# Stage between two expert parts as products of parts, its twelve dilated heads one by one

### What does this kernel compute?

```python
k_sh, v_sh = x @ w_k_shared, x @ w_v_shared          # 12 heads of 64
proj = x @ w_in_b                                    # 12 query heads, 4 memory query heads
# dilated_branch, for each of three (window, dilation) pairs of 4 heads:
s = where(valid, q @ k.T * ATT_SCALE - slope * distance, -inf)
m = max(s, -1); p = exp(s - m); l = sum(p, -1)
o = (p / l) @ v
lse = m + log(l)
# dilated_mixture: the three branches of one output head
wts = softmax(stack(lses, 0), 0)
mix = sum(wts[..., None] * O, 0)
mo = memory_attention(qm, mk, mv)                    # 4 heads
att = concatenate([mix, mo], -1) @ w_out_b
x = layer_norm(ALPHA * x + att, ln1_g, ln1_b)
expert, gate = route(x, w_router, b_router)          # 2 of 16 experts for each token
x = layer_norm(ALPHA * x + moe_ffn(x, expert, gate, w_gate, w_up, w_down), ln2_g, ln2_b)
```

### Which lines change?

In stage B the tokens, the weight blocks and the concatenated outputs are split into parts, and its projections are products of parts; its ring has five slots, and three buffers hold high parts. The memory heads' scores and softmax stand among the projections. The twelve dilated heads go one by one: the score of head h + 3, softmax of head h + 3, exponentials of head h + 2, the turn of head h and the values of head h - 1 stand side by side, with value blocks after heads 2 and 5. The exponentials are turned as they are, without a factor, and the three branches go to PSUM banks of their own. TensorE spreads the factors over 64 partitions, ScalarE copies them, and VectorE multiplies the three sums by them and adds the products. In stage A the first memory block is multiplied before the tokens of x are turned, its load no longer waits for the memory's, and the second layer's memory blocks stand between the gating steps; one of them stood at the end of the stage.

```diff
-        RING_OF = {"A": RAW, "moe0": EXPERT_SLOTS, "B": SLOTS, "moe1": EXPERT_SLOTS, "two": RAW}
+        RING_OF = {"A": RAW, "moe0": EXPERT_SLOTS, "B": RAW, "moe1": EXPERT_SLOTS, "two": RAW}
 ...
+        B_X_L, B_CAT_L = view(0, KC, SEQ, of=W_parts), view(11776, 4, SEQ, of=W_parts)
+        DIL_P = view(5632, 4, T, SEQ)
+        DIL_BIAS = [view(lo, T, SEQ) for lo in (2560, 3072, *range(7680, 9728, 512), *range(18432, 21504, 512))]
+        DIL_RATES = view(7680, 3, 2 * SEQ)
+        DIL_FACTOR = tiny(T, DIL_HEADS)
+        B_Y = [SBUFF[:, 0], PTR[:, 0], SBUFF[:, 1], PTR[:, 1]]
 ...
-            pe.e.wait_ge(s_load["x"], 16)
-            pe.to_channels(X, KC)
             mem, x = (MEM_H, MEM_L), (XH, X_L)
             pe_chan(mem, 0)
+            pe.e.wait_ge(s_load["x"], 16)
+            entry = pe.pieces.n
+            pe.to_channels(X, KC)
             pe_tok(mem)
             for i in range(2 * SG // BLK):
-                pe_tok(x, None if i else KC // 2)
+                pe_tok(x, None if i else entry)
 ...
+            pe_chan(mem)
             pe.e.wait_ge(s_free[(q_piece) % BANKS], pe.read_out(q_piece))
             pe_scores(MH, mem_q, mem_k(0))
-            pe_chan(mem)
 ...
+            pe_tok(mem)
             pe_values(MH, PRB, mem_v(0), lambda h: h, True, True)
 ...
-            pe_tok(mem)
 ...
+            v.e.wait_ge(s_load["gb"], 32)
+            v_norm(UG[:, :, SG:2 * SG], SG, LN_EPS, GB[:, 0, 0:SG], GB[:, 1, 0:SG])[-1].then_inc(s_v2p, 1)
+            v_part_low()
+            v.skip()
             v_scores(MH, PRB)
             nc.vector.reciprocal(RCP[:, 0:4, :], LSUM[:, 0:4, :])
-            v.e.wait_ge(s_load["gb"], 32)
-            v_norm(UG[:, :, SG:2 * SG], SG, LN_EPS, GB[:, 0, 0:SG], GB[:, 1, 0:SG])[-1].then_inc(s_v2p, 1)
             v_gb_free()
-            v_normalise_now = lambda: v_normalise(MH, PRB, RCP)
-            v_normalise_now()
-            v.skip()
 ...
+            sp.blocks(a["w_mem_k"][0], 0, MEM_W)
             sp.e.wait_ge(s_load["mem"], 16)
-            sp.blocks(a["w_mem_k"][0], 0, MEM_W)
             sp.blocks(a["w_mem_v"][0], 0, MEM_W)
 ...
+        v_block_at = {2: 1, 5: 2}
 ...
-            pe.gemm_chan(XT, lambda k: chunk_ready(entry, k))
-            for _ in range(6):
-                pe.gemm_chan(XT)
-            for n in range(4):
+            x = (XH, B_X_L)
+            pe_chan(x, entry)
+            for _ in range(4):
+                pe_chan(x)
+            q_piece = pe.pieces.n - 2
+            pe.e.wait_ge(s_free[q_piece % BANKS], pe.read_out(q_piece))
+            pe_scores(MH, mem_q, mem_k(1))
+            for _ in range(2):
+                pe_chan(x)
+            for n in range(2):
                 pe.e.wait_ge(s_free[(pe.pieces.n - 1 - n) % BANKS], pe.read_out(pe.pieces.n - 1 - n))
-            for heads in DTHIRDS:
-                pe_scores(heads, lambda h: QT[rows_of(h), h // 2, :], lambda h: KT[rows_of(h), h // 2, :])
-                pe.gemm_tok(XT)
-            pe_values(DHEADS, PRB, lambda h, jt: VV[:, jt, h * HD:(h + 1) * HD], lambda h: h % DIL_OUT, True, True)
-            pe_scores(MH, mem_q, mem_k(1), first_inc=s_room)
-            pe_values(MH, PRB, mem_v(1), lambda h: h, True, True)
-            pe.e.wait_ge(s_acc_free, pe.c["accf"].peek())
+            def score(h):
+                pe_scores([h], lambda h: QT[rows_of(h), h // 2, :], lambda h: KT[rows_of(h), h // 2, :])
+            def turned(h):
+                pe.e.wait_ge(s_exp, pe.c["exp"].next())
+                pe.transposes([(jt * SEQ + t * P, DIL_P[:, h % 4, t, jt * P:(jt + 1) * P], P, P)
+                               for jt in range(T) for t in range(T)])
+                return pe.pieces.n - 1
+            def values(h, n):
+                pe.e.wait_ge(s_free[n % BANKS], pe.read_out(n))
+                o = h % DIL_OUT
+                for jt in range(T):
+                    last = pe.mm(ps[rows_of(o), 4 + h // DIL_OUT, o // 2 * SEQ:(o // 2 + 1) * SEQ],
+                                 VV[:, jt, h * HD:(h + 1) * HD], PTR[:, h % 2, jt, :], start=(jt == 0), stop=(jt == T - 1))
+                return last
+            for h in range(3):
+                score(h)
+            pe_tok(x)
+            pe.e.wait_ge(s_acc_free, pe.c["accf"].next())
+            v_pieces = [pe.pieces.n - 1]
+            for h in range(DIL_HEADS):
+                n = turned(h)
+                if h:
+                    if (h - 1) % DIL_OUT == 0:
+                        done = v_pieces[(h - 1) // DIL_OUT]
+                        pe.e.wait_ge(s_free[done % BANKS], pe.read_out(done))
+                    values(h - 1, held)
+                held = n
+                if h + 3 < DIL_HEADS:
+                    score(h + 3)
+                if h in v_block_at:
+                    pe_tok(x)
+                    v_pieces.append(pe.pieces.n - 1)
+            values(DIL_HEADS - 1, held).then_inc(s_acc_full, 1)
+            pe_values(MH[:2], PRB, mem_v(1), lambda h: h, False, False, 7)
+            pe.e.wait_ge(s_factors, 1)
+            for d in range(3):
+                b = pe.take()
+                pe.e.wait_ge(s_free[b], pe.emptied())
+                for o in range(DIL_OUT):
+                    h = d * DIL_OUT + o
+                    for t in range(T):
+                        last = pe.mm(ps[rows_of(o), b, o // 2 * SEQ + t * P:o // 2 * SEQ + (t + 1) * P],
+                                     DIL_FACTOR[:, t, h:h + 1].broadcast_to([P, HD]), ident, start=True, stop=True)
+                        if d == 0 and o == 0 and t == 0:
+                            last.then_inc(s_room, 1)
+                last.then_inc(s_full[b], 1)
+            pe_values(MH[2:], PRB, mem_v(1), lambda h: h, False, True, 7)
+            pe.e.wait_ge(s_acc_free, pe.c["accf"].value(pe.c["accf"].n + 2))
             for i in range(2):
-                slot = None
+                w = pe_parts(2 * BLK)
                 for j in range(2):
-                    slot = pe.gemm_tok(CAT, kc=4, col=j * BLK, width=2 * BLK, slot=slot)
+                    b = pe.take()
+                    pe.e.wait_ge(s_free[b], pe.emptied())
+                    for t in range(T):
+                        for k in range(4):
+                            last = products(ps[:, b, t * BLK:(t + 1) * BLK],
+                                            [z[:, k, t * P:(t + 1) * P] for z in (CAT_H, B_CAT_L)],
+                                            [z[:, k, j * BLK:(j + 1) * BLK] for z in w], k == 0, k == 3)
+                    last.then_inc(s_full[b], 1)
 ...
-            copy_channels(s, 0, XT, KC, norm_col("ln2_g", 0), norm_col("ln2_b", 0))
-            for dst in [QT[:, 0:2], QT[:, 2:4], QT[:, 4:6], QM, KT[:, 0:2], KT[:, 2:4], KT[:, 4:6]]:
-                copy_piece(s, dst)
+            s_part_high()
+            gain, bias = norm_col("ln2_g", 0), norm_col("ln2_b", 0)
+            for i in (1, 0, 3, 2):
+                y = B_Y[i]
+                if i % 2:
+                    s.skip(2)
+                    b, full = (s.pieces.n - 1) % BANKS, s.filled()
+                    s.e.wait_ge(s_full[b], full)
+                    for j in range(2):
+                        c = 2 * i + j
+                        nc.scalar.activation(y[:, j, :], ps[:, b, j * SEQ:(j + 1) * SEQ], ACT.Identity,
+                                             scale=gain[:, c:c + 1], bias=bias[:, c:c + 1])
+                    s.sync()
+                else:
+                    s.e.wait_ge(s_v2a, s.c["v2a"].next())
+                    nc.scalar.activation(flat(XH[:, 2 * i:2 * i + 2, :]), flat(y), ACT.Copy).then_inc(s_a2v, 1)
+                    nc.scalar.activation(flat(XH[:, 2 * i + 2:2 * i + 4, :]), flat(B_Y[i + 1]), ACT.Copy).then_inc(s_a2v, 1)
+            s_part_high()
+            s_part_high()
+            copy_piece(s, QT[:, 0:2])
+            s_part_high()
+            copy_piece(s, QT[:, 2:4])
+            s_part_high()
+            copy_piece(s, QT[:, 4:6])
             s_load_gb(a["ln1_g"][1], a["ln1_b"][1], D)
-            for i, heads in enumerate(DTHIRDS):
-                s_scores(heads, PRB, True)
-                copy_piece(s, VV[:, :, i * BLK:(i + 1) * BLK])
+            s_part_high()
+            copy_piece(s, QM)
+            s_part_high()
+            copy_piece(s, KT[:, 0:2])
+            s_scores(MH, PRB)
+            s_part_high()
+            copy_piece(s, KT[:, 2:4])
+            s_part_high()
+            copy_piece(s, KT[:, 4:6])
+            s.skip(3)
+            def exponential(h):
+                s.e.wait_ge(s_v2a, s.c["v2a"].next())
+                for t in range(T):
+                    last = nc.scalar.activation(DIL_P[:, h % 4, t, :], SBUFF[:, h % 2, t, :], ACT.Exp, bias=NMX[:, h, t:t + 1],
+                                                accum_out=LSUM[:, h, t:t + 1])
+                last.then_inc(s_exp, 1)
+            exponential(0)
+            exponential(1)
+            copy_piece(s, VV[:, :, 0:BLK])
```

(188 more changed lines are left out.)

1 line of the change is left out of this document (removed).

### What did one profiled run look like?

One profiled execution on the slowest core, in us unless ns is written; L12 is line 12 of the kernel. 1 busy time (PEld: TensorE's weight loads), 2 busy tenths in 40 slices (PEclk: granted clock), 3 DMA queues, 4 the chain that ended last, 5 costly groups with the idle time before them and its releaser, 6 DMA issues.

```text
span 2861.6 us, 45492 instructions
## 1 busy us (share of the span) xinstructions
PE 2659.1 (93%) x19239; PEld 2040.4 (71%) x19239; DVE 1229.1 (43%) x1850; ACT 802.9 (28%) x1009; POOL 0.2 (0%) x4
## 2 busy tenths in 40 slices
PE   8899888878899888879999999999999999999998
PEld 8743333347544333359999889999999899898998
DVE  4610101024411010045566756555655667564555
ACT  4300000013201000033343432343433444422433
POOL 0000000000000000000000000000000000000000
PEclk9999999999999999999999999999999999999999
DMA  8589999981689999955563432345455544322553
GB/s 264 227 351 425 426 425 425 425 319 45 242 363 425 425 425 426 425 215 198 189 211 129 133 104 76 122 169 196 161 193 177 186 160 134 104 76 91 176 177 133
DMA packets 286231, 684.59 MB, mean 239 GB/s; under 512 B 11962, under 2 KB 217586, under 8 KB 236660
## 3 DMA queue, kind: packets, MB, share of 16 engines
q1 hardware_dynamic: 282792, 671.27, 62.1%
q10 hardware_dynamic: 3276, 10.93, 1.0%
HBM read 681.11 MB, written 1.05 MB: 238 GB/s over the span
## 4 chain that ended last, share of the span: by engine, by line
PE 71%; DMA 19%; DVE 5%; ACT 2%; issue 1%; DVEq 1%; SPq 0%; POOLq 0%; ACTq 0%
PE psum L418 69%; DMA weight_ring<-in_w_gate 14%; DMA weight_ring<-in_w_up 3%; DMA weight_ring<-in_w_down 2%; PE psum L426 1%; DVE weight_ring_parts L1766 1%; DVEq L551 1%; ACT weight_ring_parts L1758 0%; PE psum L678 0%; DVE arena L2927 0%; SPq L1622 0%; DMA weight_ring<-in_w_mem_k 0%; ACT arena L743 0%; DVE arena L2953 0%; DVE arena L1538 0%
## 5 line engine op out<-in xcount | busy, mean ns | idle before, releaser
L418 PE MATMUL psum<-weight_ring_parts,arena_parts 128*128 128x256 f32 (+1 forms) x2656 | 617.4, 318 | 1.9 <-DVE arena_parts L1846 1.9
L1766 DVE TENSOR_TENSOR weight_ring_parts<-weight_ring,weight_ring_parts 128x2048 fp32r<-128x2048 f32 x201 | 460.3, 2291 | 355.1 <-ACT weight_ring_parts L1758 349.8
L418 PE MATMUL psum<-weight_ring,arena 128*64 128x512 f32 (+1 forms) x2304 | 516.9, 565 | 74.8 <-DMA weight_ring<-in_w_gate 39.1
L418 PE MATMUL psum<-x_chan_parts,weight_ring_parts 128*128 128x256 f32 x2976 | 568.9, 281 | 10.6 <-DVE arena_parts L1842 7.6
L1758 ACT ACTIVATE weight_ring_parts<-weight_ring 128x2048 fp32r<-128x2048 f32 x201 | 384.4, 1913 | 500.2 <-POOLq L531 351.2
L418 PE MATMUL psum<-arena 64*64 64x64 f32 (+6 forms) x4616 | 490.3, 335 | 33.6 <-DVE arena L1538 15.7
L418 PEld LDWEIGHTS psum<-x_chan_parts,weight_ring_parts 128*128 128x128 f32 x2976 | 472.2, 189 | 14.7 <-issue 9.6
L418 PEld LDWEIGHTS psum<-weight_ring_parts,arena_parts 128*128 128x128 f32 x2656 | 452.5, 189 | 37.1 <-DVE arena_parts L1846 2.1
L418 PEld LDWEIGHTS psum<-weight_ring,arena 128*64 128x64 f32 (+1 forms) x2304 | 217.4, 144 | 365.9 <-issue 357.0
L418 PEld LDWEIGHTS psum<-arena 64*64 64x64 f32 (+3 forms) x4616 | 262.2, 141 | 237.1 <-issue 208.2
L418 PE MATMUL psum<-weight_ring_parts,x_chan_parts 128*128 128x256 f32 x2240 | 408.4, 285 | 2.1 <-DVE arena_parts L1842 2.1
(11 more groups left out here) (309 smaller groups left out, 1852.7 us busy)
## 6 DMA issues: line engine op xcount, KB each, us to landing
weight_ring<-in_w_gate SPq DMA_DIRECT2D x92, 1024.0 KB, 23.2
weight_ring<-in_w_up SPq DMA_DIRECT2D x92, 1024.0 KB, 22.9
weight_ring<-in_w_in SPq DMA_DIRECT2D x70, 1024.0 KB, 5.0
arena<-in_w_down SPq DMA_DIRECT2D x64, 1024.0 KB, 22.6
weight_ring<-in_w_down SPq DMA_DIRECT2D x64, 1024.0 KB, 23.2
weight_ring<-in_ffa_w_in SPq DMA_DIRECT2D x44, 1024.0 KB, 7.1
weight_ring<-in_ffb_w_in SPq DMA_DIRECT2D x44, 1024.0 KB, 6.3
arena<-in_w_gate SPq DMA_DIRECT2D x36, 1024.0 KB, 18.5
```

Of the source, the lines that this page charges most:

```text
L418: return nc.tensor.matmul(*args, **kw)
L1766: nc.vector.tensor_tensor(ring_parts[:, sl, :], ring[:, sl, :], f32(HIGH[buf]), ALU.subtract).then_inc(s_split, 1)
```

### How fast was the old version?

| | before |
|---|---|
| median of three runs | 2871.41 us |
| the profiled execution | 2863.36 us |
| its span | 2861.6 us |
| TensorE busy (matmul) | 2659.1 us, 93% |
| VectorE busy | 1229.1 us, 43% |
| ScalarE busy | 802.9 us, 28% |
| HBM read | 681.11 MB, 238 GB/s over the span |

### Faster or slower?

Change in run time: -0.31%.

The changed kernel took 2857.84 us (median of 19 runs, 2855.32 to 2870.85) against 2868.96 us for the kernel before (19 runs, 2862.42 to 2883.2): a ratio of 0.9969, 95% interval 0.9957 to 0.998. That is about 9 us faster by the ratio (the medians lie 11.1 us apart), where 22.5 us were forecast. The two profiled executions differ less, 2856.0 against 2861.6 us of span: that of the changed kernel has its median time, but that of the kernel before, 2863.36 us, lies 5.6 us under its own.

A forecast was written before the change was run, and what follows sets the result against it. TensorE was to set the pace between the expert parts, by fp32 projections, then waits for VectorE and ScalarE. Stage B 8 + 2.5 + 15 - 7 = 18.5 us plus stage one 4 us gave 22.5 us: 2849 us, range 2833 to 2866.

The forecast's parts named there:

- Stage A, forecast 4 us faster: Stage one: one of five value blocks moves from the end to where TensorE waits; 4 us net after the bare tail.
- 8 us idle in 30: Stage one: TensorE's idle time in a 30 us stretch, which the moved block was to fill.
- The heads: Stage B, from 672 us to the output projection: 57 us instead of 76, 4 us of it cheaper value blocks.
- 31 us beside 8 us of first scores and a value block: Stage B heads taken one by one: TensorE's work beside the first three scores and a value block of 8 us.
- 9 to 10 us: Stage B behind the heads: the cost of spreading factors, scaling and adding.
- the unnamed 8 us: Stage B heads: part of the 57 us counted to the output projection that no listed item names.
- The projections ahead of the heads: Stage B projections as three products of parts: a block 5.75 us instead of 7.0; 8 us in the stage's sum.
- 7 us of delays: Stage B: about 3 us making the first parts, about 4 us as the memory heads' softmax holds back VectorE's next split.
- The output projection: Stage B: 14.10 us for 128 fp32 instructions, to give back about 2.5 us as products of parts.
- That the saving passes through to the end: Second expert part's weight stream starts when stage B is done, so what the stage saves should reach the end.
- the 4 us of cheaper value blocks: Stage B: part of the heads' shortening from 76 to 57 us, already counted under the projections' ten blocks.
- The danger named, heads in series at 5.2 us each: Stage B's strongest way to slower: twelve head chains nearly in series take 62 us instead of 31; time 2880 us.

### Why was the prediction wrong?

The forecast was 22.5 us faster with 2833 to 2866 us as its range; the kernel got about 9 us faster, 2857.84 us. The direction and the two mechanisms of stage B (the second layer's attention: cheaper products of parts, and waits filled by taking the heads one by one) held; one term had the wrong sign and the largest was too big by half.

The main cause of the measured gain is the new middle of stage B: from the first dilated scores to the output projection it took 62.9 us instead of 75.5 us, as TensorE idled there for 7.1 us instead of 14.6 us and was busy for 55.8 us instead of 60.9 us, about 4 us of that through cheaper value blocks. The main causes of its smallness are that stage A (the first layer up to its experts) gave 2.7 to 5.8 us back, and that TensorE's own fp32 work filled the heads' stretch.

- **Stage A, forecast 4 us faster, measured 2.7 to 5.8 us slower. This step failed.** It held that the memory block moved from the end of the stage would fall into TensorE's waits, "8 us idle in 30". Of these 8 us, 5.8 us lay ahead of the gating products and 1.9 us ahead of the output projection. The block was put between the gating and the values, where TensorE idled for 0.2 us before. The waits ahead of the gating stayed at 5.8 us: the normalisation, moved forward, was done at 80.4 us, but the four banks were held by the memory scores until ScalarE's exponentials freed one. Gating began 1.9 us earlier (85.94 against 87.86 us), the block took its 6 us, and ScalarE then copied it and split the next weights (1.90 us on the chain) before the first copy for the values; the output projection began 7.5 us later. Without the block this projection took 24.56 instead of 28.76 us, 4.2 us less. At the old place the block had covered the residual and the statistics, and the turn of the tokens came 2.0 us after TensorE's last product; now it came after 3.4 us. The turn and the routing behind it took another 1.1 us, which makes 5.8 us. With that block alone put back the kernel took 2854.41 us, and with all of stage A as before 2853.94 us, against 2857.84 us. So the rest of the reordering is worth nothing measurable.
- **The heads, from the first dilated scores to the output projection forecast 19 us shorter (57 us instead of 76), measured 12.7 us.** The mechanism was right and TensorE's work was undersized. It was set at 31 us beside 8 us of first scores and a value block; the 8 us were right (7.9 us), but the rest was 40.0 us of work and 2.6 us of waits. How the 31 us divide was not said; the rows give about the 40 us (12.1 + 7.1 + 9.9 + 11.6 = 40.7 us). In the kernel before, the value products of a head took 1.01 us and its turn 0.59 us, and both stayed. The nine later scores took 1.1 us each, between other work, against 0.66 us in the row of the first three. The two value blocks took 5.8 us each. With the value products done twice the heads' stretch grew by 7.7 us for 9.4 us of added work, so four fifths of such work count. Behind the heads, factors, spreading and sums took 12.3 us with TensorE busy for 7.9 us, where 9 to 10 us were forecast. That the miss was not larger is luck: what the forecast listed added up to 49 us of the 57 us it counted, and the unnamed 8 us stood in for part of what was missing.
- **The projections ahead of the heads, forecast 8 us less work and 7 us of delays, measured 0.4 us longer (53.7 against 53.3 us).** The saving of a block was right in a row of blocks: 5.65 us by the distance of ScalarE's copies (642.61, 648.27, 653.92 us) instead of 7.0 us. With starts and ends, the seven blocks took 40.5 us instead of 48.96 us. The delays were right too: 2.6 us at the start, then 2.5 us in which the memory scores held all four banks until ScalarE's exponentials freed one, and 1.5 us for a split behind the normalisation. But the memory scores themselves, 2.1 us of TensorE's time, were left out of this part, so 8.4 us saved stood against 8.8 us.
- **The output projection, forecast 2.5 us shorter, measured 0.9 us.** It took 13.19 us after a pause, at a granted clock of 0.72 in its first 6 us. With the memory block back at the end of stage A the same projection took 11.66 us at 1.00: the product saving was right, the clock took it. The forecast called its old form 128 instructions; the row has 64, and nothing hangs on it.
- **That the saving passes through to the end** held, less 2.3 us lost between stage B and the first wait for weights of the second expert part: 1.6 us in turn and routing, where the router's products took 6.98 us instead of 4.94 us at a lower granted clock, and 0.8 us in the products right behind.
- **The sum.** The forecast took the 4 us of cheaper value blocks out twice, once from the projections (12 to 8 us) and once from the heads (19 to 15 us). Added up rightly, its terms give 22.5 us for stage B and 26.5 us in all, farther from the measured time; the slip was a help by luck. In the two profiled executions the misses are 9.8 us in stage A, 6.3 us in the heads, 1.4 us in the projections, 1.6 us in the output projection and 2.3 us behind it, which leaves the 5.1 us by which the second expert part's first step came earlier.
- **The danger named, heads in series at 5.2 us each,** did not come: behind the first scores and the first value block a head took 42.7 / 12 = 3.6 us, two more value blocks included, and TensorE waited for 2.6 us of these 42.7 us.

### What carries over to other kernels?

Moving work off the end of a stage pays only if the new place has idle time of its engine: look in the trace for what that engine did at that very point, and count also the copy and the split that the piece brings to the other engines' queues. Idle time counted over a window of 30 us says nothing of where it lies. The tail may have been the free place, as it was here, where the block hid the statistics.

When waits are filled by interleaving, the engine that waited becomes the limit, and the forecast is then its full work: sum it from the rows form by form, value products, scores and turns, before counting what is saved. And a buffer ring shared by all pieces carries one group's wait to the next: four scores in four banks stopped a projection that needed nothing from them.

### What did the runs show of the hardware?

The output projection of the same code took 13.19 us in the changed kernel and 13.18 us with the old stage A, but 11.66 us with the memory block at the end and 11.67 us with the values twice. The windows, first of the changed kernel's output projection and of the routing behind it:

```profile
741.00:747.00 6.00, 5.96 (x37) 5.96 (x38) 1.20 (x3) 0.00 (x0) 0.00 (x0) 0.72 0.68 287
747.00:754.30 7.30, 7.22 (x61) 7.01 (x60) 3.17 (x8) 0.00 (x0) 0.00 (x0) 1.00 0.43 146
757.50:767.50 10.00, 9.87 (x49) 9.39 (x49) 7.64 (x13) 3.21 (x5) 0.00 (x0) 0.55 1.01 425
```

The same two stretches of the kernel with the memory block at the end:

```profile
737.10:749.00 11.90, 11.65 (x96) 11.45 (x96) 4.48 (x11) 0.00 (x0) 0.00 (x0) 1.00 0.65 250
752.00:763.00 11.00, 10.78 (x53) 8.35 (x54) 8.68 (x19) 3.44 (x6) 0.00 (x0) 0.69 1.02 428
```

The routing of the kernel before:

```profile
765.00:772.50 7.50, 6.78 (x48) 6.47 (x49) 6.52 (x13) 3.22 (x5) 0.00 (x0) 0.83 1.00 422
```

A granted 1.00 is the level of 2.4 GHz, and a mean of 0.55 is nearly all at 1.2 GHz. In the changed kernel TensorE was busy for 2.55 of the 5.5 us before the output projection, and idle for the last 2.7 us of them, while VectorE scaled and added the sums; it did nothing in the 3 us before the turn of the tokens. The lower clock came after such a pause in all four kernels with the new stage B, but not after the same one each time: where the projection ran at 1.00, the routing still showed 0.69 and 0.56. It cost 1.5 us in the projection (13.19 against 11.66 us). From the turn of the tokens to the first product behind the routing the changed kernel took 16.5 us, the kernel before 15.0 us, and the 32 instructions that follow took 6.33 against 5.56 us. With the old stage A the first part took 16.5 us too, but these 32 instructions 4.04 us, so that nothing was lost there in the end. In the kernel before, with only 0.8 us of waiting ahead of the output projection, that projection ran at 1.00, and the routing at 0.83. The Trainium skill ("TensorE: Matmul & The Clock Gate", section "HAM oscillation — how this bites in real kernels") says that a wait between groups of matmuls can put the array back to its slow clock, so that the next group starts cold; the 0.72 behind the pause that ended at 741.04 us agrees, while in two of the four kernels the same pause was followed by 1.00. The Trainium skill also says that the number of matmuls at the slow clock varies between runs of one kernel (the same page, section "What's actually happening"); here one code of stage A gave 0.94 and 1.00 in the window from 102 to 132 us of two executions. Why the clock fell after one pause in one execution and after another in the next stays open, and which of the two pauses costs more was not tried.
